# Reordering the last attention steps and the first gate units of an encoder block, with eight banks for the first eight gates and the last inverses moved

## The chip, the cores and the metric

The kernel runs on the eight cores of one Trainium2 chip, each with one batch row of 2048 tokens; the cores share nothing. A time is device microseconds (us) of the slowest core, and the median of several runs is given. Engines: TensorE (PE, matmuls), VectorE (DVE), ScalarE (ACT), GpSimd (POOL) and SyncE (SP, which here only issues transfers). They run side by side and wait for each other through semaphores.

## What is computed

One block of a bidirectional encoder. Per batch row, with D = 1024:

```
h = rmsnorm(x);  q, k, v, conv_in, gate_logits = split(h @ w_in)
attn = 3 groups of 8 heads, window attention with dilation 1, 4, 16, mixed by softmax of their lse
y_a  = attn @ w_o_attn
a, b = split(conv_in);  u = depthwise_conv(a * sigmoid(b), 31 taps)
y_b  = silu(layernorm(u)) @ w_pw_conv
g_a, g_b = sigmoid(gate_logits + b_gate)
x = x + (g_a * y_a + g_b * y_b) @ w_out
x = x + (silu(gt) * up) @ w_ffn_out        # gt, up = split(rmsnorm(x) @ w_ffn_in)
```

## The kernel before

The program of each engine is written out by hand, as a list of instructions with waits on counting semaphores; nothing reorders it. An engine that waits holds back all that stands behind it in its own list.

**Attention.** `ENT` lists 50 tiles (`NE`), 17 + 17 + 16 for the three groups; 48 of them have keys (`NK`). The tensor program goes through steps `n`; in a step it projects keys of tile `n`, values of `n - 1`, queries of `n + 1`, transposes, and does scores and weighing of tile `m = n - 2`. The eight banks of PSUM are given out: 0 to 2 to the projections, 3 to the transposes (`tbank`), 4 and 5 to scores, 6 and 7 to the weighing. `expo2` is ScalarE's exp of the scores of a tile of the last group, DVE multiplies the mask in (L952) and adds the weighed values up (`add_up`, L907), semaphores `acc_a` and `acc_b` count these adds. For each of the 16 tiles of the last group the sums are divided: `inverse_ln` and `inverse_exp` (ScalarE, three activations) make the inverse, `finish(t)` (POOL, two multiplications, L1169 and L1171; semaphore `at_fin`) applies it. The last two, `finish(14)` and `finish(15)`, stand late in POOL's program, and their inverses late in ScalarE's.

**Gates.** 64 gate units, `gate(k)`: eight matmuls of 128x512 (L370) into bank `GBANK[k]`, then a sigmoid by ScalarE (L757). `GSEQ` gives unit k its 128 channels and its token block; units 0 to 3 stand between the last attention steps, the others in the order of `GORDER`: units 4 to 15, convolution groups 0 and 1, units 16 to 19, convolution groups 2 and 3, units 20 to 63. Unit k waits until the sigmoid has emptied its bank (`g_sig`). Sigmoid 3 waits for `at_fin` 28 and sigmoid 24 for `at_fin` 32, as their outputs lie where the attention's buffers are.

**Convolution and its layer norm.** The depthwise convolution is done as matmuls with Toeplitz matrices (L481) that DVE builds (`toeplitz`, L967). Sums for the layer norm are collected in banks 6 and 7. DVE then normalizes four groups of 2048 columns (`ln_rows`, four operations each, L1005 to L1010), ScalarE takes a sigmoid (`ln_sig`, L748, behind the sigmoids 27, 32, 38 and 45) and DVE multiplies (`ln_mult`, L1015; semaphore `ln_u`). SP carries each group to another layout by 16 transfers (L259, semaphore `uct`). Behind the fourth `ln_u` POOL issues the loads of `w_oa` and `w_pw`, and behind all 64 transfers that of `w_o` (L1244).

**Merge and the rest.** In `merge` PE multiplies the attention (L515) and the convolution branch (L521) with their weights; unit w = 0 waits for sigmoid 64 ahead of the first and for all 64 transfers ahead of the second. `project_out`, the second norm and the feed-forward part follow, until 1177 us.

Of the kernel before, what the change touches and what calls it, by code (L numbers as in the profile page):

```python
# [24 lines left out]
NE = len(ENT)  # L25
HASK = [t < 16 for g, t in ENT]
KI = [sum(HASK[:e]) for e in range(NE + 1)]
NK = KI[NE]
# [47 lines left out]
def build_program():  # L76
# [32 lines left out]
    def sem(name):  # L109
        if name not in sems:  # L110
            sems[name] = es.enter_context(nc.semaphore("s_" + name))
        return sems[name]
# [97 lines left out]

    GORDER = [0, 1, 2, 3, -1, -2, 4, -3, -4] + list(range(5, 16))
    GSEQ = [(0, 0), (0, 2), (0, 1), (0, 3), (1, 0), (1, 2), (1, 1), (1, 3)] + [(i, tb) for i in range(2, 16) for tb in range(NT)]
    GBANK = [0, 1, 2, 3, 4, 5] + [(k - 6) % 4 for k in range(6, 64)]

    def q_slot(m):
        return (m % 4 if ENT[m][0] == 2 else m % 8) * 128
# [57 lines left out]
    def tensor(e):  # L274
# [88 lines left out]
        def gate(k):  # L363
            i, tb = GSEQ[k]
            if k == 4:
                e.wait_ge(sem("at_exp"), 2 * NK)
            if k >= 6:
                e.wait_ge(sem("g_sig"), k - 3 if k >= 10 else k - 5)
            for kc in range(8):
                mm = e.matmul(psb[GBANK[k]], lhsT=gw_of[i][:, kc, :], rhs=hT[:, kc, tok(tb)], start=(kc == 0), stop=(kc == 7))  # L370
            mm.then_inc(sem("g_mm"), 1)

        e.wait_ge(sem("cm"), 16)
        for n in range(-1, NE + 2):
# [11 lines left out]
                e.wait_ge(sem("sc_k"), NK)  # L386
                gate(1)
            if n == NE + 1:
                e.wait_ge(sem("ev_q"), NE)
                e.wait_ge(sem("ev_k"), NK)  # L390
                gate(3)
            if am and HASK[m]:
                g, t = ENT[m]
                e.wait_ge(sem("ev_q"), m + 1 if g == 2 else m + 2)
# [24 lines left out]
            if n == NE - 1:  # L419
                e.wait_ge(sem("gx"), 16)  # L420
                e.wait_ge(sem("sc_q"), NE)
                gate(0)
            if n == NE:
                e.wait_ge(sem("v_cp"), NK)
                gate(2)
            if 0 <= n < NE:
                e.wait_ge(sem("rope_q"), n + 1)
                if n >= 1:
# [61 lines left out]
        for step in GORDER:  # L490
            if step == -1:
                e.wait_ge(sem("ug"), 64 * 16)
                e.wait_ge(sem("acc_a"), NE)
                e.wait_ge(sem("acc_b"), NE)
                e.wait_ge(sem("g_sig"), 6)
            if step >= 0:
                gates(step)
            else:
                conv(-step - 1)
# [102 lines left out]
    def scalar(e):  # L602
# [72 lines left out]
        def inverse_ln(f):  # L675
            t = ENT[f][1]
            e.wait_ge(sem("acc_a"), f + 1)
            e.wait_ge(sem("acc_b"), f + 1)
            if 2 <= t < 15:
                e.wait_ge(sem("at_fin"), 2 * (t - 1))  # L680
            if t == 15:
                e.wait_ge(sem("red_q"), NE)
                e.wait_ge(sem("red_k"), NK)
            rd = rds[2 if t == 15 else t % 2]
            e.activation(out=rd[0:64], in_=fb[t % 3][64:128, :, 0, :], func=AF.Ln).then_inc(sem("fin_ln"), 1)
            e.activation(out=rd[64:128], in_=fb[t % 3][0:64, :, 1, :], func=AF.Ln).then_inc(sem("fin_ln"), 1)

        def inverse_exp(f):
            t = ENT[f][1]
            rd = rds[2 if t == 15 else t % 2]  # L690
            e.wait_ge(sem("fin_ln"), 2 * (t + 1))
            e.activation(out=rd, in_=rd, func=AF.Exp, scale=-1.0).then_inc(sem("fin_rd"), 1)

        for n in range(-1, NE + 2):
# [40 lines left out]
            if 0 <= n - 4 < NE and ENT[n - 4][0] == 2:  # L735
                inverse_exp(n - 4)

        def cv_square(q):
            e.wait_ge(sem("cv_y"), q + 1)
            if q >= 2:  # L740
                e.wait_ge(sem("ln_mm"), q - 1)
            e.activation(out=ysq[q % 2], in_=y[:, 4 * q:4 * q + 4, :], func=AF.Square).then_inc(sem("cv_ysq"), 1)
# [7 lines left out]
        def gate(k):  # L750
# [4 lines left out]
            if k == 24:  # L755
                e.wait_ge(sem("at_fin"), 32)
            e.activation(out=gt[tb][:, i, :], in_=psb[GBANK[k]], func=AF.Sigmoid, bias=vecs[:, V_BG + i:V_BG + i + 1],  # L757
                         scale=1.0).then_inc(sem("g_sig"), 1)
# [3 lines left out]
        for step in GORDER:  # L762
            if step < 0:
                for q in range(4 * (-step - 1), 4 * -step):
                    cv_square(q)
                continue
            for k in range(4 * step, 4 * step + 4):
                if k >= 8:
                    gate(k)
                if k == 21:  # L770
                    e.wait_ge(sem("ln_var"), 1)
                    e.activation(out=rstd, in_=rstd, func=AF.Ln, bias=cf[:, 0:1], scale=1.0).then_inc(sem("ln_ln"), 1)
                    e.wait_ge(sem("ln_ln"), 1)
                    e.activation(out=rstd, in_=rstd, func=AF.Exp, scale=-0.5).then_inc(sem("ln_rs"), 1)

                    for f in (NE - 2, NE - 1):
                        inverse_ln(f)
                        inverse_exp(f)
                if k in (27, 32, 38, 45):
                    ln_sig((27, 32, 38, 45).index(k))  # L780

# [335 lines left out]
    def gpsimd(e):  # L1117
# [95 lines left out]
        e.wait_ge(sem("acc_b"), NE)  # L1213
        e.dma_start(out=wx[1], in_=w_x[1]).then_inc(sem("wx1"), 16)
        e.dma_start(out=wx[2], in_=w_x[2]).then_inc(sem("wx2"), 16)
        e.wait_ge(sem("cv_t"), 1)
        e.dma_start(out=wx[3], in_=w_x[3]).then_inc(sem("wx3"), 16)

# [11 lines left out]
        for q in range(8, 16):  # L1230
            cv_copy(q)
        load_g(9)
        finish(14)
        finish(15)
        load_g(10)
        for i in range(11, 16):
            load_g(i)
# [173 lines left out]
```

## Time and profile before

| | us |
|---|---|
| median of 3 runs (1178.90 to 1179.22) | 1178.94 |
| the profiled execution | 1178.55 |
| its span (core 0, the slowest) | 1177.0 |
| spans of the eight cores | 1172.7 to 1177.0 |
| PE busy | 1117.8 (95% of the span) |
| DVE, ACT, POOL busy | 635.1, 429.2, 374.8 |

The profile is of one execution. A span runs from the first to the last instruction of a core; the execution's time is 1.55 us longer. Busy time of a matmul includes its way through the array, so rows overlap by about 0.16 us, and a run of matmuls of 512 columns advances by 0.216 us each at full clock. All times of rows are microseconds from the start of the core's span.

### The profile page before, as it was taken

The numbers are of one execution on the slowest core, as the hardware profiler recorded it, in microseconds if no ns is written. First come the engines' busy times: TensorE is split into PE (matmuls) and PEld (weight loads), VectorE is DVE, ScalarE is ACT, GpSimd is POOL, SyncE is SP. The second block draws the span as 40 slices with busy tenths as digits, with TensorE's granted clock in tenths as the row PEclk, the third lists the DMA queues.
The fourth block names the chain that finished last, engine by engine and source line by source line (L and its number), as shares of the span: only waits on it lengthen the run. The fifth ranks groups of instructions, "written<-read, shape, count | busy, mean of one in ns | idle before, by whom it ended". The sixth has DMA issues, their size and how long they took to land.

```text
span 1177.0 us, 19687 instructions; the slowest of 8 cores (1172.7 to 1177.0 us)
## 1 busy us (share of the span) xinstructions
PE 1117.8 (95%) x6219; PEld 552.8 (47%) x6336; DVE 635.1 (54%) x870; ACT 429.2 (36%) x742; POOL 374.8 (32%) x515
## 2 busy tenths in 40 slices
PE   4898999899989998988999999999999999999998
PEld 1343555555556664543444444444444444444443
DVE  5454777788888997479245775121332122332134
ACT  3634666566656886455412223111001111001100
POOL 1004766666664887341045544000000000000000
PEclk9999999999999999998999999999999999999999
DMA  8933140600020003213762237833101233000025
GB/s 196 235 57 50 18 80 2 108 2 2 2 46 2 2 2 51 35 19 55 122 127 72 72 100 124 134 65 54 28 1 27 54 62 56 1 1 1 1 90 197
DMA packets 39540, 69.17 MB, mean 59 GB/s; under 512 B 19984, under 2 KB 20624, under 8 KB 37136
## 3 DMA queue, kind: packets, MB, share of 16 engines
q0 software_dynamic: 11808, 38.34, 19.3%
q1 hardware_dynamic: 27632, 29.56, 9.0%
q8 instruction: 55, 0.90, 0.3%
q14 instruction: 45, 0.37, 0.1%
HBM read 93.64 MB, written 8.39 MB: 87 GB/s over the span
## 4 chain that ended last, share of the span: by engine, by line
PE 89%; DMA 2%; issue 2%; ACT 2%; DVE 2%; POOL 2%; ACTq 0%; SPq 0%; DVEq 0%; POOLq 0%
PE ps_all L314 20%; PE ps_all L580 13%; PE ps_all L596 13%; PE ps_all L575 13%; PE ps_all L370 9%; PE ps_all L548 4%; PE ps_all L358 3%; PE ps_all L515 2%; PE ps_all L521 2%; DMA arena<-xb 2%; PE ps_all L333 1%; PE ps_all L302 1%; PE ps_all L316 1%; PE ps_all L433 1%; DVE arena L846 1%
## 5 line engine op out<-in xcount | busy, mean ns | idle before, releaser
L314 PE MATMUL ps_all<-arena 128*128 128x512 bf16 x1063 | 255.2, 383 | 5.8 <-DVE arena L921 2.6
L1083 DVE TENSOR_TENSOR arena<-ps_all,arena 128x512 bf16<-128x512 f32 x88 | 60.8, 691 | 235.4 <-PE ps_all L580 235.4
L801 ACT ACTIVATE arena<-ps_all 128x512 f32<-128x512 f32 x88 | 52.5, 597 | 356.6 <-PE ps_all L575 356.5
L314 PEld LDWEIGHTS ps_all<-arena 128*128 128x128 bf16 x1112 | 123.7, 120 | 101.0 <-issue 15.5
L580 PE MATMUL ps_all<-arena 128*128 128x512 bf16 x690 | 165.1, 379 | 0.7
L575 PE MATMUL ps_all<-arena 128*128 128x512 bf16 x690 | 164.8, 379 | 0.9 <-issue 0.2
L596 PE MATMUL ps_all<-arena 128*128 128x512 bf16 x690 | 151.7, 379 | 0.7
L370 PE MATMUL ps_all<-arena 128*128 128x512 bf16 x471 | 108.0, 389 | 7.3 <-ACT arena L757 6.6
L1105 DVE TENSOR_TENSOR arena<-ps_all,arena 128x512 f32<-128x512 f32 x96 | 66.4, 692 | 85.7 <-PE ps_all L596 85.7
L575 PEld LDWEIGHTS ps_all<-arena 128*128 128x128 bf16 x704 | 68.9, 98 | 83.4 <-issue 0.9
L596 PEld LDWEIGHTS ps_all<-arena 128*128 128x128 bf16 x704 | 68.9, 98 | 83.1
L580 PEld LDWEIGHTS ps_all<-arena 128*128 128x128 bf16 x704 | 68.9, 98 | 83.0
L1260 POOL DMA_DIRECT2D arena<-w_fi x22 | 11.9, 543 | 254.8 <-PE ps_all L580 254.2
L1150 POOL TENSOR_TENSOR arena<-arena 128x128 f32<-128x128 bf16 x98 | 55.3, 564 | 98.6 <-DVE arena L921 95.7
L370 PEld LDWEIGHTS ps_all<-arena 128*128 128x128 bf16 x480 | 47.8, 100 | 66.6 <-issue 13.2
L921 DVE TENSOR_TENSOR arena<-ps_all,arena 128x512 bf16<-128x512 f32 x98 | 67.6, 690 | 19.6 <-ACT arena L654 19.6
L914 DVE TENSOR_REDUCE arena<-arena 128x8 f32<-128x512 bf16 x98 | 66.7, 680 | 14.6 <-ACT arena L704 13.3
L664 ACT ACTIVATE arena<-ps_all 128x1024 bf16<-128x1024 f32 x64 | 65.3, 1021 | 9.3 <-PE ps_all L333 8.0
L1114 POOL TENSOR_TENSOR arena<-arena,cm_sb 128x1024 bf16<-128x1024 bf16 x32 | 68.0, 2126 | 0.0
L757 ACT ACTIVATE arena<-ps_all,vecs_sb 128x512 bf16<-128x512 f32 x64 | 43.2, 687 | 58.1 <-PE ps_all L370 51.3
L548 PE MATMUL ps_all<-arena 128*128 128x512 bf16 x250 | 56.2, 379 | 2.9 <-DVE arena L1058 1.9
L652 ACT ACTIVATE arena<-arena,cf_sb 128x8 f32<-128x8 f32 x98 | 29.5, 301 | 68.7 <-DVE arena L914 64.9
(144 smaller groups left out, 1393.5 us busy)
## 6 DMA issues: line engine op xcount, KB each, us to landing
arena<-w_fi POOLq DMA_DIRECT2D x22, 512.0 KB, 6.3
arena<-w_a POOLq DMA_DIRECT2D x9, 1024.0 KB, 11.0
arena<-xb SPq DMA_DIRECT2D x32, 256.0 KB, 2.9
outT<-arena SPq DMA_DIRECT2D x32, 256.0 KB, 2.3
arena<-xb SPq DMA_DIRECT2D x3, 2048.0 KB, 12.5
arena<-w_fo POOLq DMA_DIRECT2D x22, 256.0 KB, 7.8
arena<-arena SPq DMA_DIRECT2D x128, 32.0 KB
arena<-w_g POOLq DMA_DIRECT2D x15, 256.0 KB, 3.7
```

What stands on the lines that cost most here:

```text
L314: mm = e.matmul(psb[bank], lhsT=hT[:, kc, toks], rhs=w[:, kc, :], start=(kc == 0), stop=(kc == 7))
L370: mm = e.matmul(psb[GBANK[k]], lhsT=gw_of[i][:, kc, :], rhs=hT[:, kc, tok(tb)], start=(kc == 0), stop=(kc == 7))
L548: mm = e.matmul(psb[4 + u % 2], lhsT=wo[:, c, kc, :], rhs=z[tb % 2][:, kc, :], start=(kc == 0), stop=(kc == 7))
L575: mm = e.matmul(psb[2 * (nf % 2)], lhsT=fiw[f % 6][:, 0, kc, :], rhs=h2[tb][:, kc, :], start=(kc == 0), stop=(kc == 7))
L580: mm = e.matmul(psb[2 * (nf % 2) + 1], lhsT=fiw[f % 6][:, 1, kc, :], rhs=h2[tb][:, kc, :], start=(kc == 0), stop=(kc == 7))
L596: mm = e.matmul(psb[4 + nd % 4], lhsT=fo[:, c * 128:(c + 1) * 128], rhs=aT[tb][:, fi, :], start=(fi == 0), stop=(fi == len(grp) - 1))
L664: e.activation(out=pv[:, :, :, 0:nq], in_=st[:, :, :, 0:nq], func=AF.Exp, scale=0.125).then_inc(sem("at_exp"), 1)
L914: e.tensor_reduce(out=ss[i % 2], in_=sq.rearrange("p (h c) -> p h c", h=8), axis=AX.X, op=ALU.add).then_inc(sem(rdsem), 1)
L921: e.tensor_tensor(out=out[i % 2].rearrange("p (h c) -> p h c", h=8), in0=psb[bank].rearrange("p (h c) -> p h c", h=8), in1=rb, op=ALU.mult ...
L1083: e.tensor_tensor(out=aT[tb][:, fi, :], in0=psb[2 * (nf % 2) + 1], in1=sgf[nf % 2], op=ALU.mult).then_inc(sem("ffn_a"), 1)
L1105: e.tensor_tensor(out=x1[tb][:, c, :], in0=psb[4 + nd % 4], in1=x1[tb][:, c, :], op=ALU.add).then_inc(sem("ffn_acc"), 1)
L1114: return e.tensor_tensor(out=pv, in0=pv, in1=mb, op=ALU.mult)
```

## The change

Four things are altered. Gate unit 2 moves from step `NE` to the start of step `NE + 1`, and unit 3 from there to behind the last scores. The first eight gate units get the eight banks one each (`GBANK`), where units 6 and 7 went to banks 0 and 1 before; unit 6 now waits for all adds of the attention, and the waits for sigmoids follow the new banks. The two last inverses stand on ScalarE directly behind the attention, ahead of the sigmoids. `finish(14)` and `finish(15)` stand on POOL behind the loads of the second and third tap weights.

```diff
-    GBANK = [0, 1, 2, 3, 4, 5] + [(k - 6) % 4 for k in range(6, 64)]
+    GBANK = list(range(8)) + [k % 4 for k in range(8, 64)]
...
             if k == 4:
                 e.wait_ge(sem("at_exp"), 2 * NK)
-            if k >= 6:
-                e.wait_ge(sem("g_sig"), k - 3 if k >= 10 else k - 5)
+            if k == 6:
+                e.wait_ge(sem("acc_a"), NE)
+                e.wait_ge(sem("acc_b"), NE)
+            if k >= 8:
+                e.wait_ge(sem("g_sig"), k - 7 if k < 12 else k - 3)
...
             if n == NE + 1:
-                e.wait_ge(sem("ev_q"), NE)
-                e.wait_ge(sem("ev_k"), NK)
-                gate(3)
+                e.wait_ge(sem("v_cp"), NK)
+                gate(2)
...
-            if n == NE:
-                e.wait_ge(sem("v_cp"), NK)
-                gate(2)
+            if n == NE + 1:
+                e.wait_ge(sem("ev_q"), NE)
+                gate(3)
...
             if step == -1:
                 e.wait_ge(sem("ug"), 64 * 16)
                 e.wait_ge(sem("acc_a"), NE)
                 e.wait_ge(sem("acc_b"), NE)
-                e.wait_ge(sem("g_sig"), 6)
+                e.wait_ge(sem("g_sig"), 8)
...
+        for f in (NE - 2, NE - 1):
+            inverse_ln(f)
+            inverse_exp(f)
+
         def cv_square(q):
...
                     e.activation(out=rstd, in_=rstd, func=AF.Exp, scale=-0.5).then_inc(sem("ln_rs"), 1)
-
-                    for f in (NE - 2, NE - 1):
-                        inverse_ln(f)
-                        inverse_exp(f)
...
         e.dma_start(out=wx[2], in_=w_x[2]).then_inc(sem("wx2"), 16)
+        finish(14)
+        finish(15)
         e.wait_ge(sem("cv_t"), 1)
         e.dma_start(out=wx[3], in_=w_x[3]).then_inc(sem("wx3"), 16)
...
         load_g(9)
-        finish(14)
-        finish(15)
         load_g(10)
```

On PE, this is the end of the attention before, from the value projection of tile 49 (L314); L442 is the key transpose, L358 the weighing, L342 the scores, L370 a gate unit.

```order
L314 MATMUL ps_all<-arena 128x512 x8
L370 MATMUL ps_all<-arena,gx_sb 128x512 x8
L442 MATMUL ps_all<-cm_sb,arena 128x128 x4
L358 MATMUL ps_all<-arena 128x128 x8
L370 MATMUL ps_all<-arena,gx_sb 128x512 x8
L342 MATMUL ps_all<-arena 128x128 x8
L358 MATMUL ps_all<-arena 128x128 x8
L370 MATMUL ps_all<-arena 128x512 x96
```

The same place in the changed program, whose lines below L370 are numbered 2 or 3 higher (L444 is the transpose, L373 the gate unit):

```order
L314 MATMUL ps_all<-arena 128x512 x8
L444 MATMUL ps_all<-cm_sb,arena 128x128 x4
L358 MATMUL ps_all<-arena 128x128 x8
L373 MATMUL ps_all<-arena,gx_sb 128x512 x8
L342 MATMUL ps_all<-arena 128x128 x8
L373 MATMUL ps_all<-arena,gx_sb 128x512 x8
L358 MATMUL ps_all<-arena 128x128 x8
L373 MATMUL ps_all<-arena 128x512 x96
```

Unit 2 went behind the weighing of tile 48, and unit 3 behind the scores of tile 49, ahead of its weighing.

On ScalarE, before, from the last exp of the scores (L671) through the inverse of tile 47 (L685, L686, L692), the sigmoids (L757), squares of the convolution (L742) and the layer norm's root (L772, L774) to the last two inverses:

```order
L671 ACTIVATE arena<-ps_all 128x2x2x256
L685 ACTIVATE arena<-arena 64x4x128
L686 ACTIVATE arena<-arena 64x4x128
L692 ACTIVATE arena<-arena 128x4x128
L757 ACTIVATE arena<-ps_all,vecs_sb 128x512 x16
L742 ACTIVATE arena<-arena 128x512 x8
L757 ACTIVATE arena<-ps_all,vecs_sb 128x512 x4
L742 ACTIVATE arena<-arena 128x512 x8
L757 ACTIVATE arena<-ps_all,vecs_sb 128x512 x2
L772 ACTIVATE arena<-arena,cf_sb 128x128
L774 ACTIVATE arena<-arena 128x128
L685 ACTIVATE arena<-arena 64x512
```

And in the changed program (L687, L688, L694 are an inverse, L763 the sigmoid, L748 the squares, L778 and L780 the root):

```order
L694 ACTIVATE arena<-arena 128x4x128
L687 ACTIVATE arena<-arena 64x512
L688 ACTIVATE arena<-arena 64x512
L694 ACTIVATE arena<-arena 128x512
L763 ACTIVATE arena<-ps_all,vecs_sb 128x512 x16
L748 ACTIVATE arena<-arena 128x512 x8
L763 ACTIVATE arena<-ps_all,vecs_sb 128x512 x4
L748 ACTIVATE arena<-arena 128x512 x8
L763 ACTIVATE arena<-ps_all,vecs_sb 128x512 x2
L778 ACTIVATE arena<-arena,cf_sb 128x128
L780 ACTIVATE arena<-arena 128x128
L763 ACTIVATE arena<-ps_all,vecs_sb 128x512 x6
```

The six activations of the last two inverses left the place behind the root and stand ahead of the first sigmoid.

## Rows read from the trace of the kernel before

**Rows 1.** The list of cores: span and mean granted TensorE clock.

```profile
core 0: 1177.0 us, clock 0.992
...
core 5: 1175.6 us, clock 0.994
```

**Rows 2.** Waits of PE, core 0, 447 to 600 us: total, times, longest.

```profile
PE ps_all L370 <- ACT arena L757: 6.6, 2, 4.4
```

**Rows 3.** Timeline, core 0, end of the attention: start, duration, engine, line, operation.

```profile
454.10 1.01 DVE L907 TENSOR_TENSOR arena<-ps_all,arena 128x512 f32<-128x512 f32 x1
454.67 1.89 PE L370 MATMUL ps_all<-arena,gx_sb 128*128 128x512 bf16 x8 [0.95 <-ACT arena L725]
...
459.28 0.40 PE L342 MATMUL ps_all<-arena 64*128 64x128 bf16 x8
461.01 0.69 DVE L952 TENSOR_TENSOR arena<-arena,cm_sb 128x1024 bf16<-128x1024 bf16 x1 [2.75 <-ACT arena L671]
462.07 0.38 PE L358 MATMUL ps_all<-arena 128*128 128x128 bf16 x4 [2.39 <-DVE arena L952]
462.78 0.38 PE L358 MATMUL ps_all<-arena 128*128 128x128 bf16 x4 [0.33 <-DVE arena L907]
```

**Rows 4.** Stretches of core 0: length, PE busy (count), granted clock, DMA share, GB/s.

```profile
463.10:466.80 3.70, 3.48 (x11) 0.55 0.50 95
533.00:538.00 5.00, 5.00 (x12) 0.50 0.33 52
```

**Rows 5.** Timeline, core 0, gate units 20 to 28 and their sigmoids.

```profile
512.20 10.52 PE L370 MATMUL ps_all<-arena 128*128 128x512 bf16 x47
...
516.61 1.28 ACT L772 ACT_TABLE_LOAD   x1
524.91 3.61 PE L370 MATMUL ps_all<-arena 128*128 128x512 bf16 x16 [2.19 <-ACT arena L757]
532.14 2.42 ACT L757 ACTIVATE arena<-ps_all,vecs_sb 128x512 bf16<-128x512 f32 x4 [6.80 <-POOL arena L1171]
532.97 27.30 PE L370 MATMUL ps_all<-arena 128*128 128x512 bf16 x112 [4.45 <-ACT arena L757]
```

**Rows 6.** Timeline, core 0: divisions on POOL and layer norm on DVE.

```profile
458.16 1.25 POOL L1169 TENSOR_TENSOR arena<-arena 64x512 bf16<-64x512 f32 x1
...
521.21 3.17 DVE L1009 TENSOR_TENSOR arena<-arena,vecs_sb 128x2048 f32<-128x2048 f32 x1
528.91 3.13 POOL L1171 TENSOR_TENSOR arena<-arena 64x512 bf16<-64x512 f32 x1
562.09 2.28 DVE L1015 TENSOR_TENSOR arena<-arena 128x2048 bf16<-128x2048 f32 x1
```

**Rows 7.** Core 0: SP's issues (ns min/median/max, first and last start), then the timeline.

```profile
L259 SPq DMA_DIRECT2D arena<-arena x64: 608/609/9642, 541.3 to 595.0; - x64
...
597.83 1.05 POOL L1244 DMA_DIRECT2D arena<-w_o  x2 [24.51 <-DMA arena<-arena]
598.96 1.02 PE L515 MATMUL ps_all<-arena 128*128 128x512 bf16 x4 [1.14 <-ACT arena L757]
```

**Rows 8.** Timeline, core 5: units 4 and 20, third product, transfers in, merge.

```profile
464.42 20.88 PE L370 MATMUL ps_all<-arena 128*128 128x512 bf16 x96
511.92 10.52 PE L370 MATMUL ps_all<-arena 128*128 128x512 bf16 x48
561.82 2.29 DVE L1015 TENSOR_TENSOR arena<-arena 128x2048 bf16<-128x2048 f32 x1
...
597.54 1.05 POOL L1244 DMA_DIRECT2D arena<-w_o  x2 [25.34 <-DMA arena<-arena]
598.71 1.03 PE L521 MATMUL ps_all<-arena 128*128 128x512 bf16 x4
```

**Rows 9.** Timeline, core 7: the first two products of the merge.

```profile
594.33 1.02 PE L515 MATMUL ps_all<-arena 128*128 128x512 bf16 x4 [1.14 <-ACT arena L757]
595.39 1.02 PE L521 MATMUL ps_all<-arena 128*128 128x512 bf16 x4
```

## Prediction

> **What bounds the kernel now.** I read the spans of the cores first [rows 1]: the metric is the slowest core, core 0 at 1177.0 us, with core 5 behind it at 1175.6. The profiled execution took 1178.55 us, so 1.55 us lie outside its span; the median of the runs shown is 1178.94, 0.4 above that. TensorE (PE) is busy for 95% of the span, so what can be won is where it stands still or runs at a lower clock. The waits of PE from the last attention steps to the merge [rows 2] name the largest: two waits of a gate unit for ScalarE's sigmoid, 6.6 us together. Two stretches matter.
>
> The first is the end of the attention [rows 3]. Gate unit 2 starts at 454.67 after an idle 0.95; the last scores go out at 459.28; the last weighing starts its first half at 462.07 (PE had stood still for 2.39 us, for exp and mask of the same tile) and its second at 462.78, so unit 4 begins at 463.0. There PE's granted clock is at its lower level, 1.2 GHz: 0.55 of full speed over 3.7 us [rows 4], a loss of about 1.7 us (3.7 x 0.45).
>
> The second is the run of gate units behind the convolution [rows 5]. Units 20 to 25 run from 512.20 at 1.73 us each (48 matmuls of 0.216). ScalarE has the logarithm's table loaded at 516.61 for the layer norm, then does six activations of the last two inverses, loads the sigmoid's table and is back at 524.1; so unit 26 starts at 524.91. Sigmoid 24 then waits for the last two divisions on GpSimd (POOL), until 532.14, and unit 28 starts at 532.97. Eight units take 20.77 us instead of 13.81: 6.96 us of stall. Behind it PE runs at 0.50 for 5 us [rows 4], another 2.5. Together about 9.5 us on core 0.
>
> What is nearly late too must be known before any of this is booked. VectorE's (DVE) layer norm produces the convolution branch in four groups; SP carries each away with 16 small transfers, and the merge's second product waits for all 64. Their issues take 0.61 us, one 9.6 us [rows 7]. Core 0 has them all by 597.83, when POOL gets past its wait for them, and PE needs them at 598.96 + 0.86 = 599.82: 2.0 us of slack. On core 7 they were already late: the second product starts 1.06 behind the first, where 0.86 is its length [rows 9].
>
> **The change, part by part.** (1) *Order of the last steps.* Gate unit 2 moves behind the weighing of tile 48, unit 3 behind the last scores. PE is free for the key transposes at 454.67 - 0.95 - 0.22 = 453.50, done 453.72. The mask of tile 48 ends as DVE's add begins, 454.1; a weighing starts 0.37 behind a mask's end (461.01 + 0.69 against 462.07), so at 454.5, and its second half waits for that add, 455.11, plus the 0.15 seen at the end: 455.26 to 455.48. Unit 2 runs to 457.21, the last scores start at 457.3. Weighing follows scores by 2.79 and 3.50 us in its two halves (462.07 and 462.78 less 459.28), and unit 3 now fills 1.73 of that: 460.09 and 460.80, unit 4 at 461.02. Against 463.00 that is **-2.0 us**. The wait for the mask is cut to some 0.7 us; nothing new is queued behind it but unit 4. DVE's last key copy, now behind the add of 455.11, is done at 455.5, before the scores ask for it.
>
> (2) *The clock behind it.* The long hole of 2.4 us with almost nothing before it becomes four of 0.5 to 0.8 us between matmuls. Bounds: 0, if the clock falls as before, and 1.7. Nearest row: between 454 and 460, where holes of 0.95 and 0.23 stand between matmuls, there was no fall. I take **-1.7**. Core 5 showed no low stretch there (its twelve units ran 20.88 us [rows 8]), so it gains 0 here.
>
> (3) *Eight banks, and the inverses in front of the sigmoids.* The two inverses are six activations of about 0.65 us, back to back, 4.1 us. ScalarE has expo at about 457.9 to 458.9 and tile 47's inverse to 461.0, tile 48's to 463.0; tile 49's waits for DVE's last add (462.9) and ends at 465.0; table load, first sigmoid at 466.3, where it was 464.25. Unit 8 starts at 461.02 + 6.9 = 467.9 and now needs only sigmoid 0, at 466.9. With the old banks unit 6, at 464.5, would have waited; the eight banks are what hides this, by 1.0 us. Units 6 and 7 wait for the last adds, 463.0 against 464.5. Cost 0; were the cover gone, 1 to 2 us. On POOL the two divisions now stand between the issues of the second and third tap loads, beside DVE's two Toeplitz products: worst, four operations of 3.1 us from 465.7, 478; the third tap load and gate weights 5 wait behind them, used after 490. The convolution starts at 481.7 and needs the Toeplitz products by then. Cost 0.
>
> (4) *The stall at the layer norm.* Only two activations and two table loads stay: sigmoid 22 starts at about 520.0, unit 26 would start at 522.56. PE gains 6.96 + 2.5 = 9.5, were it alone. But DVE is now the later one. Its two-input operations of 2048 columns took 3.17 us beside POOL's divisions against 2.28 without [rows 6]; four of them were so (3.17, 3.17, 3.35, 3.17), 3.7 us in sum. The third product ended at 562.09 + 2.28 = 564.37, now 3.7 earlier from the convolution's end. From there SP has 32 issues and its blocked one, whatever the fourth product does: the transfers were in 33.4 us later on core 0 (597.83), and 33.4 on core 5 (561.82 + 2.29 to 597.54) [rows 7, 8]. POOL's row may be some tenths behind the landing. So counted from unit 20's start, the merge's second product can go at (564.37 - 512.20) - 3.7 + 33.2 = 81.7 us. Core 0 had 87.6, core 5 86.8 (598.71 - 511.92). PE by itself would be there at 78.1. So core 0 gains **5.9**, core 5 **5.1**, and the uncovered 3.6 us become a new wait of PE for the transfers at the first merge.
>
> Weighed against this: the Trainium skill, "SBUF — State Buffer", section "Who interferes with whom", says that a VectorE operation with two SBUF inputs and a GpSimd operation that reads SBUF hold the shared port in turn, the second blocked until the first is done. POOL's operations were indeed 3.13 beside 1.25 us alone [rows 6], so its side agrees; DVE's lost 0.88 each, not a whole 1.25. By the rule the gain for DVE would be 4 x 1.25 = 5.0, and the time 1.3 us lower.
>
> (5) *The new wait.* It follows 1.14 us of idle and half a microsecond or more of matmul and is about 3 us. The hole of 2.4 in (1) cost 1.7 at the clock, that of 4.45 cost 2.5, that of 2.19 on core 0 nothing: bounds 0 and 2.5, I take **+1.7**, from the nearest row.
>
> Sum: core 0: 1177.0 - 2.0 - 1.7 - 5.9 + 1.7 = 1169.1. Core 5: 1175.6 - 2.0 - 0 - 5.1 + 1.7 = 1170.2, the new slowest. With 1.55 outside: **1171.7 us**.
>
> **The rivals.** *A: the transfers don't bind.* SP's blocked issue falls beside two weight loads of 1 MB; if it is shorter in the new place, PE's own arrival holds: core 5 gains 2.0 + 8.7, span 1164.9, 1166.5 us. Against it: 33.4 on both cores. 0.15.
> *B: the early gain is smaller*, since the clock falls all the same at the end of the attention (+1.7 on every core, core 5 included), or the late sigmoids hold unit 8: 1173.4. For it: the margin of 1.0. 0.14.
> *C: the port is held in whole turns*, as (4) has it: 1170.4 us. Against it: 3.17 is 2.28 + 0.88. 0.08.
> *D: slower.* The loads of the two 1 MB weights now begin when a group and a half of the small transfers are still to be issued, and SP is blocked twice, 9.6 us each. 1171.7 + 9.6 = 1181.3. It decides from 7.0 us of extra delay on. For it: the load's issue waits only for the fourth product, and in the new order that comes about 4.4 us behind the third (one sigmoid activation of 1.9 us and two steps of DVE between them), so more transfers are still to go. 0.04.
> *E: no change*, if everything at the merge waits for some transfer fixed in time by other traffic: 0.04 (the rest of the mass; 1178 to 1181).
>
> **How the numbers follow.** The forecast has 0.55. Own range 1169.5 to 1173.0: the clock's terms each may be 0 to 2.5. The range for 8 in 10 takes in A's upper half, B and C: 1166.6 to 1174.8. A measurement of this kernel tells about 0.2% (2.4 us) from no change. Faster: forecast, A, B and C, 0.92. Same 0.04, slower 0.04.
>
> **What would show it.** In the new profile: unit 4's first matmul about 2 us earlier against the last tile's V projection, with a wait of under 1 us for the mask; a granted clock of 1.0 there; sigmoid 0 later than before and no wait of unit 8; no stall of gate units between units 20 and 63; DVE's layer norm operations all at 2.3 us; and PE's longest wait in this stretch at the second product of merge 0, released by a DMA, 2 to 4 us, with a low clock behind it on some cores. Wrong it would be by a merge that waits for nothing (A), by waits of units 8 to 11 for sigmoids (B), or by a second blocked issue of SP (D).

## The result, and the profile after

Five runs of the changed kernel gave a median of **1171.98 us** (1171.38 to 1173.77) against 1178.94 (1177.99 to 1179.28) before: ratio 0.9939, 95% interval 0.9928 to 0.9950. The forecast was 1171.7. The profiled execution took 1173.02 us, with its slowest core at 1171.5. In some executions the cores of one die run at a lower clock and the time is some per cent longer; the medians and ratios below leave these out.

The list of cores of the changed kernel, span and mean granted clock, where before stood [rows 1]:

```profile
core 0: 1161.9 us, clock 0.998
...
core 5: 1165.5 us, clock 0.997
core 6: 1171.5 us, clock 0.992
...
```

The spans now spread over 10 us, where they spread over 4, and the slowest is core 6. Its waits of PE from the attention's end to the merge (total, times, longest), where before had [rows 2]:

```profile
PE ps_all L523 <- DMA arena<-arena: 4.7, 1, 4.7
PE ps_all L517 <- ACT arena L763: 1.1, 1, 1.1
PE ps_all L358 <- DVE arena L954: 0.8, 1, 0.8
PE ps_all L468 <- POOL arena L1227: 0.7, 2, 0.5
...
```

The waits of gate units for sigmoids (6.6 us before) are gone. The longest is now the merge's second product (L523) for the small transfers of the convolution branch.

The end of the attention on core 6, in order of time, to be read against [rows 3]:

```profile
454.06 0.39 PE L444 MATMUL ps_all<-cm_sb,arena 128*128 128x128 bf16 x4
455.07 0.38 PE L358 MATMUL ps_all<-arena 128*128 128x128 bf16 x4 [0.63 <-ACT arena L727]
455.80 0.38 PE L358 MATMUL ps_all<-arena 128*128 128x128 bf16 x4 [0.34 <-DVE arena L909]
456.02 1.89 PE L373 MATMUL ps_all<-arena,gx_sb 128*128 128x512 bf16 x8
457.84 0.40 PE L342 MATMUL ps_all<-arena 64*128 64x128 bf16 x8
458.17 1.90 PE L373 MATMUL ps_all<-arena,gx_sb 128*128 128x512 bf16 x8
...
458.70 1.26 POOL L1171 TENSOR_TENSOR arena<-arena 64x512 bf16<-64x512 f32 x1
459.58 0.93 DVE L954 TENSOR_TENSOR arena<-arena,cm_sb 128x1024 bf16<-128x1024 bf16 x1 [2.60 <-ACT arena L673]
460.10 1.54 POOL L1173 TENSOR_TENSOR arena<-arena 64x512 bf16<-64x512 f32 x1
...
460.87 0.38 PE L358 MATMUL ps_all<-arena 128*128 128x128 bf16 x4 [0.79 <-DVE arena L954]
461.60 0.38 PE L358 MATMUL ps_all<-arena 128*128 128x128 bf16 x4 [0.35 <-DVE arena L909]
```

Unit 3 (458.17) fills the time of exp and mask; PE waits 0.79 us for the mask where it waited 2.39. The mask itself took 0.93 us, where it had taken 0.69; it starts while the first multiplication of tile 44's division (458.70) still has 0.38 us to run.

Stretches of core 6 (length, PE busy, granted clock, DMA share, GB/s), against [rows 4]: the end of the attention, units 20 to 63, and the start of the merge.

```profile
455.00:470.00 15.00, 13.39 (x77) 1.00 0.59 98
509.00:586.00 77.00, 76.12 (x347) 1.00 0.44 77
592.00:596.00 4.00, 3.62 (x9) 0.50 0.88 175
```

The two low stretches of before are gone, and a new one stands at the merge, behind the wait for the transfers. For that wait, on core 6, against [rows 6, 7]: SP's issues, with ns min/median/max and first and last start, and the same 64 issues in SP's timeline:

```profile
L259 SPq DMA_DIRECT2D arena<-arena x64: 608/609/7964, 534.8 to 586.7; - x64
...
534.77 52.54 SPq L259 DMA_DIRECT2D arena<-arena  x64
```

One of them took 7.96 us, and the last ended at 587.31. The timeline of the same core:

```profile
518.37 2.29 DVE L1011 TENSOR_TENSOR arena<-arena,vecs_sb 128x2048 f32<-128x2048 f32 x1
...
555.54 2.29 DVE L1017 TENSOR_TENSOR arena<-arena 128x2048 bf16<-128x2048 f32 x1
562.77 0.53 POOL L1242 DMA_DIRECT2D arena<-w_oa  x1 [3.83 <-DVE arena L1017]
586.63 1.02 PE L517 MATMUL ps_all<-arena 128*128 128x512 bf16 x4 [1.14 <-ACT arena L763]
592.38 1.86 PE L523 MATMUL ps_all<-arena 128*128 128x512 bf16 x4 [4.73 <-DMA arena<-arena]
592.78 1.05 POOL L1246 DMA_DIRECT2D arena<-w_o  x2 [28.95 <-DMA arena<-arena]
```

The layer norm's operation takes 2.29 us (3.17 beside the divisions before). The third product is done at 557.8, the transfers are in 35.0 us later by POOL's row, and PE, ready at 587.5, waits until 592.4. These 35.0 us have two parts: SP's last issue ends 29.5 us behind the third product, and POOL's row comes 5.5 us behind that. On the eight cores the first part is 28.5 to 31.0 us, so core 6 is in its middle. The second is 2.2 to 2.5 us on six cores, 3.2 on core 3 and 5.5 on core 6: some 3 of the 4.7 us that the slowest core waits come from a late landing and not from the blocked issue. Why it landed late, no run shows. The slowest core of the kernel with the inverses alone (core 5, 4.4 us) and core 3 of the one with the old banks (4.9 us) have the same.

Since each core starts the attention's last steps at another time, I compare stages. This table is worked out from the timelines of PE: g is the start of a gate unit, a and b those of the merge's first and second product, tail the rest of the span. Lag is from the third product's end to POOL's row behind the last transfer.

| kernel, core | g0 | g0 to g4 | g4 to g20 | g20 to a | a to b | tail | lag |
|---|---|---|---|---|---|---|---|
| before, 0 | 447.0 | 16.01 | 49.19 | 86.76 | 0.86 | 577.2 | 33.5 |
| before, 5 | 448.4 | 16.01 | 47.50 | 85.93 | 0.86 | 576.9 | 33.4 |
| before, 6 | 447.8 | 15.99 | 49.19 | 84.24 | 0.86 | 576.8 | 32.6 |
| changed, 0 | 444.4 | 14.31 | 47.50 | 77.27 | 1.52 | 576.9 | 30.7 |
| changed, 5 | 443.9 | 14.30 | 47.49 | 77.28 | 4.13 | 578.4 | 33.3 |
| changed, 6 | 447.5 | 14.34 | 47.51 | 77.27 | 5.75 | 579.1 | 35.0 |
| order and banks only, 3 | 448.9 | 14.29 | 47.50 | 86.85 | 0.86 | 576.9 | 33.4 |
| inverses only, 5 | 447.9 | 16.01 | 50.17 | 77.28 | 5.71 | 578.9 | 34.9 |
| old banks, 3 | 448.6 | 14.33 | 50.34 | 77.28 | 5.95 | 579.2 | 35.2 |
| unit 3 before scores, 5 | 446.9 | 15.78 | 49.19 | 77.27 | 4.08 | 578.5 | 33.3 |
| loads behind transfers, 7 | 447.2 | 14.30 | 47.50 | 85.82 | 6.37 | 579.8 | 24.5 |
| last group from GpSimd, 7 | 449.3 | 14.31 | 47.50 | 77.28 | 0.86 | 577.0 | 29.6 |

### The profile page after: what moved, and what is told of

Same layout as the page of the kernel before. It is cut to its first block, busy times and chain, and to the rows that moved or that the text cites. A ratio compares the mean times of both kernels' runs of the same rounds, so it can differ in the third digit from the quotient of the medians.

```text
span 1171.5 us, 19686 instructions; the slowest of 8 cores (1161.9 to 1171.5 us)
## 1 busy us (share of the span) xinstructions
PE 1116.4 (95%) x6219; PEld 551.9 (47%) x6336; DVE 631.7 (54%) x870; ACT 428.0 (37%) x742; POOL 373.8 (32%) x515
## 4 chain that ended last, share of the span: by engine, by line
PE 84%; DVE 5%; DMA 3%; issue 3%; SPq 2%; ACT 2%; POOL 1%; DVEq 0%; ACTq 0%; POOLq 0%
PE ps_all L314 20%; PE ps_all L582 13%; PE ps_all L598 13%; PE ps_all L577 13%; PE ps_all L550 4%; PE ps_all L358 3%; PE ps_all L373 3%; PE ps_all L523 2%; PE ps_all L517 2%; SPq L259 2%; DMA arena<-xb 2%; PE ps_all L333 1%; PE ps_all L302 1%; PE ps_all L316 1%; PE ps_all L435 1%
## 5 line engine op out<-in xcount | busy, mean ns | idle before, releaser
L314 PE MATMUL ps_all<-arena 128*128 128x512 bf16 x1063 | 255.3, 383 | 5.8 <-DVE arena L923 2.6
L314 PEld LDWEIGHTS ps_all<-arena 128*128 128x128 bf16 x1112 | 123.7, 120 | 101.1 <-issue 15.5
L373 PE MATMUL ps_all<-arena 128*128 128x512 bf16 x471 | 103.6, 379 | 0.5
L373 PEld LDWEIGHTS ps_all<-arena 128*128 128x128 bf16 x480 | 46.8, 98 | 56.4 <-issue 0.2
L763 ACT ACTIVATE arena<-ps_all,vecs_sb 128x512 bf16<-128x512 f32 x64 | 41.8, 689 | 40.0 <-PE ps_all L373 39.9
L654 ACT ACTIVATE arena<-arena,cf_sb 128x8 f32<-128x8 f32 x98 | 29.5, 301 | 68.7 <-DVE arena L916 64.9
```

Of the source, the lines that this page charges most:

```text
L314: mm = e.matmul(psb[bank], lhsT=hT[:, kc, toks], rhs=w[:, kc, :], start=(kc == 0), stop=(kc == 7))
```

## The experiments

The theory is that of the prediction: three gains on PE (order of the last steps, the clock behind it, the stall between units 20 and 63), the third cut short by the transfers, whose wait costs a low clock besides. The rivals: the stall is all there was; the wait at the merge covers something else that would bind anyway; the transfers are slow by themselves.

**Order and banks only.** The inverses and divisions go back to their late places.

```diff
-        for f in (NE - 2, NE - 1):
-            inverse_ln(f)
-            inverse_exp(f)
...
                     e.activation(out=rstd, in_=rstd, func=AF.Exp, scale=-0.5).then_inc(sem("ln_rs"), 1)
+                    for f in (NE - 2, NE - 1):
+                        inverse_ln(f)
+                        inverse_exp(f)
...
-        finish(14)
-        finish(15)
         e.wait_ge(sem("cv_t"), 1)
...
         load_g(9)
+        finish(14)
+        finish(15)
```

> The changed kernel with the last two inverses back behind the layer norm's root on ScalarE and their divisions back behind gate weights 9 on GpSimd; the new order of the last attention steps and the eight banks stay. Theory (three gains: order 1.7 us, clock behind it 1.7, stall at the layer norm 5 to 6): only the first two are left, no low granted clock between units 2 and 15, the stalls of 2.2 and 4.5 us of units 26 and 28 as before, the first sigmoid about 2 us earlier than in the changed kernel; about 1175.5 us. Rival (the order alone gives nothing, all came from the stall): 1178.5 to 1179.

Measured: 1176.54 us, ratio 0.9978 (0.9969 to 0.9988), by the ratio 2.6 us (1.4 to 3.7) below the kernel before. PE's waits on core 3, the slowest:

```profile
PE ps_all L373 <- ACT arena L759: 6.7, 2, 4.5
...
PE ps_all L358 <- DVE arena L954: 0.8, 1, 0.8
```

The stalls are back as before, the mask wait is short, and g4 to g20 is 47.50 on all eight cores, so there was no low clock. The rival that the order gives nothing is out; 2.6 us lies under the 3.4 of the two terms, which its interval holds.

**Inverses only.** The other half alone, on the kernel before.

```diff
+        for f in (NE - 2, NE - 1):
+            inverse_ln(f)
+            inverse_exp(f)
+
         def cv_square(q):
...
-                    for f in (NE - 2, NE - 1):
-                        inverse_ln(f)
-                        inverse_exp(f)
...
+        finish(14)
+        finish(15)
         e.wait_ge(sem("cv_t"), 1)
...
-        finish(14)
-        finish(15)
         load_g(10)
```

> The kernel before with only the inverses and the two divisions moved, order of units 2 and 3 and the banks as before. Theory: the mask wait of 2.4 us and the low clock behind it stay, and the first sigmoid comes at about 5 us behind the start of unit 4, so unit 6 waits 0.5 to 1.5 us for it; the stalls between units 20 and 63 are gone and the merge waits 0.5 to 5 us for the transfers. About 1175.5 us (1178.9 less 5.1 plus 1.7 for the clock at the merge). Rival (the stall was all there was): 1172.5.

Measured: 1177.37 us, ratio 0.9986 (0.9976 to 0.9995), 1.7 us (0.6 to 2.8) below the kernel before. On core 5, the slowest:

```profile
PE ps_all L521 <- DMA arena<-arena: 4.7, 1, 4.7
PE ps_all L358 <- DVE arena L952: 2.4, 1, 2.4
...
PE ps_all L370 <- ACT arena L761: 0.8, 1, 0.8
```

All three waits are there as the theory has them (the wait for the sigmoid was 0.8 us, and 2.5 on cores 2 and 6), and the stalls between units 20 and 63 are gone. But the time is 1.9 us above the expectation: of 9.5 us that PE gains there, 1.7 arrive. This core's transfers had the long lag of 34.9 us, and it is the slowest core that counts. The two halves alone give 2.6 and 1.7, the whole change 7.2. By the stages 1.0 us of the difference is the banks: g4 to g20 takes 50.0 to 50.2 us here on all eight cores, low clock or not, where it took 49.19 on core 0 before, since unit 6 waits for sigmoid 0, and the whole layer norm stands behind it. The other 1.9 us are no more than the three intervals leave open.

**Old banks.** Units 6 and 7 in banks 0 and 1.

```diff
-    GBANK = list(range(8)) + [k % 4 for k in range(8, 64)]
+    GBANK = [0, 1, 2, 3, 4, 5] + [(k - 6) % 4 for k in range(6, 64)]
...
-            if k == 6:
-                e.wait_ge(sem("acc_a"), NE)
-                e.wait_ge(sem("acc_b"), NE)
-            if k >= 8:
-                e.wait_ge(sem("g_sig"), k - 7 if k < 12 else k - 3)
+            if k >= 6:
+                e.wait_ge(sem("g_sig"), k - 3 if k >= 10 else k - 5)
```

> The changed kernel with the old bank numbers, units 6 and 7 in banks 0 and 1 and so behind sigmoids 0 and 1. Theory: unit 6 waits about 2.8 us for sigmoid 0 (it would start 3.5 us behind unit 4, the sigmoid ends 6.3 behind it), everything behind it shifts, on some cores with a low clock for another 1.7: 1174.8 to 1176.5 us. Rival (a delay there is swallowed, since the merge waits for transfers anyway): 1172.

Measured: 1176.42 us, ratio 0.9977 (0.9966 to 0.9988), 4.4 us above the changed kernel. On core 3:

```profile
PE ps_all L520 <- DMA arena<-arena: 4.9, 1, 4.9
PE ps_all L370 <- ACT arena L760: 2.7, 1, 2.7
```

The wait of 2.7 us is as computed, g4 to g20 grows by 2.8 (2.6 on core 5, and 4.3 to 4.5 on cores 2, 4 and 7, with the clock), and nothing swallows it: the merge waits for transfers whose own start moves with it. Core 3 has no low clock in this stretch; what it has besides the 2.8 is a lag of 35.2 us.

**Unit 3 ahead of the last scores.**

```diff
                 gate(2)
+                e.wait_ge(sem("ev_q"), NE)
+                e.wait_ge(sem("ev_k"), NK)
+                gate(3)
...
-            if n == NE + 1:
-                e.wait_ge(sem("ev_q"), NE)
-                gate(3)
```

> The changed kernel with gate unit 3 ahead of the last scores instead of behind them; all else as changed. Theory (what the new order wins is that unit 3 fills the wait for exp and mask): the last weighing waits for the mask about 2.4 us, unit 4 starts 16.0 us behind unit 0 instead of 14.3, and on most cores the clock is low behind it. Rival (the gain came from unit 2's place): 14.5 us or less. One look at the rows; the time would be some 3 us above the changed kernel's.

Measured in one execution: 1173.26 us, 1.3 us above the changed kernel where some 3 were expected; from one execution the time decides nothing, as unit 0 alone starts anywhere from 442.6 to 448.2 on its cores. The stages do. The timeline of PE on core 5:

```profile
458.95 0.40 PE L342 MATMUL ps_all<-arena 64*128 64x128 bf16 x8
461.74 0.38 PE L358 MATMUL ps_all<-arena 128*128 128x128 bf16 x4 [2.39 <-DVE arena L954]
```

The stretch behind it (length, PE busy, the other engines, granted clock, DMA share, GB/s):

```profile
463.00:467.00 4.00, 4.00 (x13) 1.45 (x12) 3.76 (x3) 3.73 (x7) 3.19 (x4) 0.57 0.16 30
```

The mask wait of 2.39 us is back, g0 to g4 is 15.8 instead of 14.3, and the clock fell on five of eight cores (g4 to g20 49.2). Of the 1.7 us that the new order wins, 1.5 are unit 3's place; unit 2's gives the remaining 0.2.

**Three groups of transfers.** This kernel leaves out the fourth group, so a quarter of the convolution's part of the merge is made from other data.

```diff
-        for cc in range(4):
+        for cc in range(3):
             e.wait_ge(sem("ln_u"), cc + 1)
...
-                    e.wait_ge(sem("uct"), 64 * 16)
+                    e.wait_ge(sem("uct"), 48 * 16)
```

> The changed kernel with only three of the four groups of 16 small transfers of the convolution branch; the fourth group isn't carried over, so the convolution's part of the merge uses what lies there. Theory (the merge waits for the fourth group's transfers behind the two 1 MB loads, and the wait costs a low clock besides): no wait for transfers at the merge, granted clock 1.0 there, 1167.4 us. Rival (what the wait covers is needed for something else anyway, such as the weights' loads): 1171 to 1172.

Measured: 1167.47 us, ratio 0.9906 (0.9892 to 0.9920). The merge on core 3:

```profile
587.01 1.02 PE L517 MATMUL ps_all<-arena 128*128 128x512 bf16 x4 [1.14 <-ACT arena L763]
587.87 1.03 PE L523 MATMUL ps_all<-arena 128*128 128x512 bf16 x4
```

No core waits there or has a low clock behind it, and the time is 4.5 us less than the changed kernel's: that is what the transfers keep back. Nothing else binds behind them.

**The loads behind the transfers.**

```diff
-        e.wait_ge(sem("ln_u"), 4)
-        e.dma_start(out=woa, ...
-        e.dma_start(out=wpw, ...
         e.wait_ge(sem("uct"), 64 * 16)
+        e.dma_start(out=woa, ...
+        e.dma_start(out=wpw, ...
```

> The changed kernel with the two 1 MB loads issued only when all 64 small transfers are in. The price of the loads for the transfers by itself: theory: no issue of SP over 1 us, last transfer in about 24 us behind the third product (32 issues of 0.65 and 2 to 3 us of landing); PE then waits about 10 us at the first product of the merge for its weight. Rival (transfers are slow by themselves): 31 us or more still.

Measured in one execution: 1182.51 us. SP's issues, and the timeline of PE's merge, on core 7:

```profile
L259 SPq DMA_DIRECT2D arena<-arena x64: 608/609/1617, 534.4 to 577.8; - x64
```

```profile
594.80 1.87 PE L517 MATMUL ps_all<-arena 128*128 128x512 bf16 x4 [9.69 <-DMA arena<-w_oa]
```

The lag is 24.2 to 24.5 us on all eight cores, the longest issue 1.6 us, and PE waits 9.7 us for the first weight and 4.5 for the second. So the loads of 2 MB cost the transfers 6 to 11 us, and 24 us is what they need by themselves: 21.0 until SP's last issue ends, and 3.3 to 3.6 to the landing.

**Early loads.** The loads go behind the first and second product.

```diff
         load_g(10)
-        for i in range(11, 16):
-            load_g(i)
-        e.wait_ge(sem("ln_u"), 4)
+        load_g(11)
+        e.wait_ge(sem("ln_u"), 1)
         e.dma_start(out=woa, ...
+        load_g(12)
+        load_g(13)
+        e.wait_ge(sem("ln_u"), 2)
         e.dma_start(out=wpw, ...
+        load_g(14)
+        load_g(15)
```

> The changed kernel with the two 1 MB loads of the merge's weights issued behind the first and the second product of the layer norm (between gate weights 11 and 12, and 13 and 14) instead of both behind the fourth. Theory (the merge waits since these loads block SP while the last two groups of small transfers are to go): SP's blocked issues fall into the first two groups; the last transfer is in about 28 us behind the third product instead of 31 to 35; the wait at the merge falls from 0.5 to 4.7 us to under 1, and the clock isn't lowered there. About 1168 us. Rival (SP's 64 issues and the engines' total work set the end, wherever the loads stand): the wait stays, 1171 to 1172.

Measured: 1169.99 us, ratio 0.9918 (0.9903 to 0.9934); the changed kernel beside it on the same chip, below, 1171.57 and 0.9931, and the intervals overlap. SP's issues, and the timeline of PE, on core 4:

```profile
L259 SPq DMA_DIRECT2D arena<-arena x64: 608/609/3629, 536.6 to 589.1; - x64
```

```profile
591.63 1.87 PE L523 MATMUL ps_all<-arena 128*128 128x512 bf16 x4 [2.14 <-DMA arena<-arena]
```

The expectation of 28 us of lag was wrong, it is 29.8 to 32.5 (30.7 to 33.3 in the changed kernel beside it), and the rival holds more of it, though the time lies between the two. Here SP issues without a pause from the first product on: its 64 issues took 53.1 us on core 4 (44.0 where no load was beside them). In the changed kernel it waits for groups two and three, on core 6 (total, times, longest; the longest is the wait for the first group):

```profile
SPq L255 <- DVE arena L1017: 410.8, 3, 408.8
```

These two waits, 2.0 us together, are all the slack there is. Blocked earlier, SP is late earlier, and no issue of it goes much sooner.

**Early loads, and the division of tile 44 first.** As the last, and in GpSimd's last step one gate weight load stands ahead of the division, three behind it.

```diff
             if n == NE + 1:
-                for i in range(1, 5):
-                    load_g(i)
+                load_g(1)
...
                 finish(ENT[n - 5][1])
+            if n == NE + 1:
+                for i in range(2, 5):
+                    load_g(i)
```

> As the one with early loads, and GpSimd issues only one of the four gate weight loads ahead of the division of tile 44, the other three behind it, so that the division is nearly over when the last mask starts. Theory (the last mask took 0.93 instead of 0.69 us since it ran beside that division): mask about 0.7 us, unit 4 starts 14.1 us behind unit 0 instead of 14.3, sigmoid 0 some tenths earlier; 0.2 us less than the early loads alone, which the time can't tell but the rows can. Rival (the mask is slower for another reason): mask 0.9, 14.3 us.

Measured: 1169.07 us, ratio 0.9913 (0.9899 to 0.9927), not to be told from the last. Division and mask on core 0:

```profile
459.43 1.26 POOL L1173 TENSOR_TENSOR arena<-arena 64x512 bf16<-64x512 f32 x1
460.37 0.87 DVE L954 TENSOR_TENSOR arena<-arena,cm_sb 128x1024 bf16<-128x1024 bf16 x1 [2.59 <-ACT arena L673]
```

The division still reached 0.32 us into the mask, which took 0.87; unit 0 to 4 is 14.22 to 14.24 on the other seven cores instead of 14.31, and 14.30 on core 0 itself. The direction is the theory's, but the division was not cleared, so the 0.69 isn't shown.

**The changed kernel again**, on the chip of the last three.

> The changed kernel once more, beside the two with early loads on the same chip. Ratio to the kernel before 0.994 again; per core, unit 0 to unit 4 in 14.3 us, unit 20 to the merge in 77.3 us, transfers in 31 to 35 us behind the third product.

Measured: 1171.57 us, ratio 0.9931 (0.9916 to 0.9947), all stages as the first time, lag 30.7 to 33.3.

**The fourth group issued by ScalarE**, two behind each of the sigmoids 50 to 57.

```diff
-        for cc in range(4):
+        for cc in range(3):
             e.wait_ge(sem("ln_u"), cc + 1)
...
                     ln_sig((27, 32, 38, 45).index(k))
+                if 50 <= k < 58:
+                    if k == 50:
+                        e.wait_ge(sem("ln_u"), 4)
+                    for j in (2 * (k - 50), 2 * (k - 50) + 1):
+                        e.dma_start(out=ucT[8 * j:8 * j + 8, 3, :].rearrange("p (f m) -> p f m", f=16),
+                                    in_=uc[:, 48 + j, :]).then_inc(sem("uct"), 16)
```

> The changed kernel with the fourth group of 16 small transfers issued by ScalarE, two behind each of the sigmoids 50 to 57, instead of by SP. Theory (the merge waits because one queue issues 64 transfers of 0.65 us each and is blocked some 9 us besides): SP has 48 to issue and is done at about 24 us behind the third product even with its blocked issues, ScalarE's sixteen at about 20; no wait at the merge, granted clock 1.0 there; about 1167.5 us, as with three groups. ScalarE is then busy for 1.9 of 1.73 us per unit for eight units, which the four banks cover. Rival (the transfers' bytes and their small pieces fill the engines, whoever issues them): a wait of 1 to 4 us stays, 1171.

Measured: 1172.79 us, ratio 0.9947 (0.9933 to 0.9961). On core 7, a sigmoid and the issues of ScalarE's queue, and PE's gate units:

```profile
568.92 8.72 ACTq L787 DMA_DIRECT2D arena<-arena  x2
577.74 0.69 ACT L763 ACTIVATE arena<-ps_all,vecs_sb 128x512 bf16<-128x512 f32 x1 [8.15 <-issue]
578.58 15.01 PE L373 MATMUL ps_all<-arena 128*128 128x512 bf16 x56 [3.57 <-ACT arena L763]
```

Neither theory nor rival: the merge waits for nothing, but one of ScalarE's own issues was blocked for most of 8.7 us beside the loads, the sigmoids behind it came late, and PE waited in the gate units instead, 1.3 to 3.6 us, with a low clock behind the waits of 3.4 us and more (g20 to a 78.9 to 83.8, the wait and the clock together). The wait had moved.

**The fourth group issued by GpSimd**, behind the two loads, with a semaphore of its own (`uct3`).

```diff
         e.dma_start(out=wpw, ...
-        e.wait_ge(sem("uct"), 64 * 16)
+        for j in range(16):
+            e.dma_start(out=ucT[8 * j:8 * j + 8, 3, :].rearrange("p (f m) -> p f m", f=16),
+                        in_=uc[:, 48 + j, :]).then_inc(sem("uct3"), 16)
+        e.wait_ge(sem("uct"), 48 * 16)
+        e.wait_ge(sem("uct3"), 16 * 16)
```

> The changed kernel with the fourth group of small transfers issued by GpSimd behind the two 1 MB loads. Theory: they queue behind the loads, which end 17 us after their issue, and GpSimd needs near 1 us for each issue; the last is in about 24 to 28 us behind the third product, a little ahead of PE's need at 29.7 (77.3 + 0.9 us behind unit 20, the third product ending 48.5 behind it); 1167.5 to 1169 us. Rival (GpSimd's own issues are slower than SP's): the merge waits as before or longer, 1171 or more.

Measured: **1167.34 us**, ratio 0.9900 (0.9886 to 0.9914). GpSimd and the merge on core 7, the slowest:

```profile
565.59 9.46 POOL L1246 DMA_DIRECT2D arena<-arena  x16
588.41 1.02 PE L517 MATMUL ps_all<-arena 128*128 128x512 bf16 x4 [1.14 <-ACT arena L764]
589.27 1.03 PE L524 MATMUL ps_all<-arena 128*128 128x512 bf16 x4
```

Seven of eight cores don't wait at the merge (core 1: 0.4 us), and the tails are 577.0 to 577.4. GpSimd's issues took 0.6 us each, not 1. The lag was 27.7 to 30.6 us, not the 24 to 28 expected, against a need of 29.7: the last transfer landed 12 to 15 us behind its issue, and the margin is thin. This version is faster than both kernels, by 11.6 us than its before and by 4.6 than the changed one; with the time of three groups it has all that the wait had kept back.

## Why the prediction was right

**What bounds.** The waits named were those that the change took away, and the transfers, called nearly late, are what holds it now.

**(1) The order, -2.0.** The step was right in kind and 0.3 too large: g0 to g4 fell from 16.01 to 14.31, **1.70 us**. The missed term is mostly the mask. I took its 0.69 us from a place without POOL beside it; in the new place it starts at 459.58, in the middle of tile 44's division, and takes 0.93. Unit 3's place is what wins, as the kernel with it ahead of the scores shows.

**(2) The clock, -1.7, 0 on core 5.** Measured 49.19 less 47.50, 1.69, and 0 on core 5.

**(3) Banks and early inverses, 0.** Sigmoid 0 was forecast to end 1.0 us ahead of unit 8. On core 6:

```profile
466.00 1.28 ACT L763 ACT_TABLE_LOAD   x1
467.30 5.89 ACT L763 ACTIVATE arena<-ps_all,vecs_sb 128x512 bf16<-128x512 f32 x10
...
466.40 2.48 POOL L1171 TENSOR_TENSOR arena<-arena 64x512 bf16<-64x512 f32 x1
469.02 4.33 POOL L1173 TENSOR_TENSOR arena<-arena 64x512 bf16<-64x512 f32 x1
```

It ended at 467.30 + 0.69 = 467.99, unit 8 starts at 461.85 + 6.91 = 468.76: 0.8 us. The old banks gave 2.7 us of wait, so this cover was needed. Beside the Toeplitz products one of the divisions' operations took 4.33 us, more than my 3.1 for one, and the last was done at 476.2, ahead of my 478.

**(4) The stall, -9.5 on PE, -5.9 and -5.1 with the transfers.** g20 to a fell from 86.76 to 77.27 on core 0, 9.49 us. The third product stands 48.5 us behind unit 20 in the changed kernel as worked out (506.25 to 554.73 on core 0). The second product of the merge was to start 81.7 us behind unit 20: core 5 has 81.41 (505.68 to 587.09), core 0 78.8, core 6 83.0 (509.36 to 592.38). The lag I held at 33.2, from cores 0 and 5, was 31.9 to 33.5 on the eight cores before and 30.7 to 35.0 after, and that spread is the largest term that I had not priced.

On the port: rival C took 1.25 us for each of DVE's four operations. Three of them gained 0.88 and one 1.06, and the row of before next to [rows 6] tells why:

```profile
520.89 1.34 POOL L1169 TENSOR_TENSOR arena<-arena 64x512 bf16<-64x512 f32 x1 [0.55 <-ACT arena L692]
```

DVE's operation starts at 521.21, when only 1.02 us of POOL's is left, and loses 0.88. The next three start with 1.02, 1.19 and 1.01 us left and lose 0.88, 1.06 and 0.88. The Trainium skill, "SBUF — State Buffer", section "Who interferes with whom", has the later operation blocked until the first is done; the trace agrees when the rest of the first is counted and not its whole. It was my use of the rule that missed.

**(5) The new wait's clock, +1.7.** Tails are 578.3 to 579.1 on cores 1, 2, 3, 5 and 6, which waited 2.0 to 4.7 us, against 576.9 before, and 576.9 to 577.6 on cores 0, 4 and 7, which waited 0.5 to 1.8. So it cost 1.4 to 2.2 where it fell. The 1.7 was right for most; on core 6, the slowest, it was 2.3 (576.8 before).

**The sum.** I named core 5 as the new slowest, at 1170.2. It was at 1165.5, and core 6 at 1171.5. The step that failed is the summation by cores from one execution: core 5's unit 0 started 4.5 us earlier than before (443.9, 448.4 before), and core 0's 2.6 earlier, which no edit made. The slowest core is one that starts late and has a long lag. By the prediction's terms core 6 would have been at 1174.9 - 2.0 - 1.7 - 3.4 + 1.7 = 1169.5 (3.4 is 85.1 less 81.7). It gained 0.3 by its start, 1.65 by the order, 1.68 by the clock and 2.1 between unit 20 and the merge (85.10 to 83.02), and lost 2.3 in the tail: 1171.5. So the sum was 2.0 us too low for the core that set the time, mostly by the lag (1.3) and the clock (0.6). That a sum for a core that turned out not to be the slowest lies 0.3 us from the median is luck; the kinds of gain and their sizes on most cores are what was forecast.

**Rivals.** A (transfers don't bind) would have been 1166.5; three groups gave 1167.47. B's delay didn't come: unit 8 had 0.8 us to spare, and no low clock followed. C (1170.4) is out by its own rows: the third product came 3.7 us earlier, not 5.0. D (a second blocked issue) didn't come either: each core had one, of 7.7 to 8.9 us.

## What to carry to other kernels

Before booking the gain of a stall, ask what arrives next at the same place: here up to 9.5 us were freed on the tensor engine, and of the way from unit 20 to the merge's second product 8.8, 5.4 and 2.1 us could be had on cores 0, 5 and 6, since that product waits for a chain of 64 issues on one queue. A queue that issues nearly without a pause has hardly any slack anywhere: moving its disturbance earlier won nothing that could be measured, taking issues off it did, but not by an engine whose own work stands behind them. Compare cores by stages, not by spans.

## What the runs showed of the hardware

The longest issue of a transfer took 4.4 to 10.5 us, core by core, beside two loads of 1 MB issued together (3.2 to 6.1 where the loads came 12 us apart), and the engine that issues it stood still for that time: SP for 7.96 us (only transfers stand behind it there), ScalarE for most of 8.72 (3.6 us of TensorE). Without the loads the longest issue took 1.6 us. GpSimd issued 16 of the same transfers in 9.46 us behind the same loads, without a blocked one, while one of SP's was blocked for 8.85 us.

The granted clock fell to half behind the merge on the five cores that had waited there 2.0 to 4.7 us, and not on the three that had waited 0.5 to 1.84. The other kernels have the same wait at this place: each core that waited 1.98 us or more had the low clock, none that waited 1.36 or less, and between 1.59 and 1.91 us four of ten had it. Before the change a hole of 2.2 us between units was followed by a low clock on four of eight cores. Why 64 transfers of 32 KB lag 30.7 us on one core and 35.0 on another in one and the same program stays open; no run here took other cores' traffic away.
